# Adaptive-norm modulation: weights as the stationary operand of one-column matmuls, sums straight into PSUM columns

**Profiler page.** How to read it: one execution, slowest core, us unless ns; L and a number is a source line. 1 busy time by engine, 2 the same in 40 slices (tenths; PEclk the granted TensorE clock), 3 DMA queues, 4 the chain that set the end, 5 groups by cost and what they waited for, 6 DMA issues and landing times.

```text
span 1733.8 us, 34333 instructions
## 1 busy us (share of the span) xinstructions
PE 1653.8 (95%) x11657; PEld 1528.1 (88%) x11657; DVE 1177.9 (68%) x2369; ACT 922.7 (53%) x1713; POOL 435.5 (25%) x344
## 2 busy tenths in 40 slices
PE   7999989999999988999999999999999999999998
PEld 5999778888988868988999999989999988888886
DVE  4785378887445557458646999979888755555554
ACT  2765523333445555456445444479898755555554
POOL 3000042442000000500004777776565400000000
PEclk9999989999999999999999999999999999999999
DMA  9655301012834324533754555555444466666663
GB/s 300 217 179 184 121 25 50 24 48 81 260 98 146 122 86 126 172 98 122 187 114 117 166 169 169 169 159 146 132 137 135 153 196 192 192 192 192 194 192 132
DMA packets 211809, 255.54 MB, mean 147 GB/s; under 512 B 15912, under 2 KB 193804, under 8 KB 211724
## 3 DMA queue, kind: packets, MB, share of 16 engines
q1 hardware_dynamic: 211723, 254.39, 48.5%
HBM read 253.29 MB, written 1.05 MB: 147 GB/s over the span
## 4 chain that ended last, share of the span: by engine, by line
PE 74%; DVE 12%; issue 5%; DMA 4%; ACT 3%; SPq 2%; DVEq 1%; ACTq 0%
PE ps L2042 21%; PE ps L2576 20%; PE ps L2558 9%; DMA raw<-in_u_experts 3%; PE ps L2546 3%; PE ps L2062 2%; DVE raw L1813 2%; PE ps L2198 2%; PE ps L2289 2%; PE ps L2209 2%; PE ps L2210 2%; SPq L547 1%; PE ps L2130 1%; PE ps L2356 1%; DVE w_lo L1253 1%
## 5 line engine op out<-in xcount | busy, mean ns | idle before, releaser
L675 POOL TENSOR_TENSOR w_lo<-raw,w_hi 128x1024 fp32r<-128x1024 f32 x128 | 307.4, 2405 | 335.3 <-ACT w_hi L1131 335.3
L2042 PE MATMUL ps<-x_hi,w_hi 128*128 128x256 f32 x1088 | 312.9, 288 | 7.6 <-DVE x_lo L1361 3.1
L2042 PE MATMUL ps<-x_lo,w_hi 128*128 128x256 f32 x1088 | 308.4, 283 | 0.0
L2042 PE MATMUL ps<-x_hi,w_lo 128*128 128x256 f32 x1088 | 308.3, 283 | 0.0
L2001 DVE TENSOR_TENSOR w_lo<-raw,w_hi 128x1024 fp32r<-128x1024 f32 x124 | 152.0, 1226 | 143.3 <-ACT w_hi L1231 143.3
L1231 ACT ACTIVATE w_hi<-raw 128x1024 fp32r<-128x1024 f32 x124 | 131.6, 1061 | 167.9 <-PE ps L2576 167.9
L2042 PEld LDWEIGHTS ps<-x_hi,w_hi 128*128 128x128 f32 x1088 | 209.3, 192 | 11.8 <-issue 5.1
L2042 PEld LDWEIGHTS ps<-x_lo,w_hi 128*128 128x128 f32 x1088 | 209.5, 193 | 0.3 <-issue 0.2
L2042 PEld LDWEIGHTS ps<-x_hi,w_lo 128*128 128x128 f32 x1088 | 209.2, 192 | 0.0
L1131 ACT ACTIVATE w_hi<-raw 128x1024 fp32r<-128x1024 f32 x128 | 134.9, 1054 | 119.9 <-DVE raw L1813 119.8
L2521 PE MATMUL ps<-x_hi,w_hi 128*128 128x256 f32 x576 | 166.7, 289 | 10.3 <-ACT arena L1153 10.0
(11 more groups left out here) (394 smaller groups left out, 3850.7 us busy)
## 6 DMA issues: line engine op xcount, KB each, us to landing
raw<-in_u_experts SPq DMA_DIRECT2D x512, 128.0 KB, 2.7
raw<-in_v_experts SPq DMA_DIRECT2D x128, 512.0 KB, 4.3
arena<-in_ada_w SPq DMA_DIRECT2D x22, 1024.0 KB, 5.5
raw<-in_a_w_in SPq DMA_DIRECT2D x12, 1024.0 KB, 5.3
arena<-in_a_w_in SPq DMA_DIRECT2D x12, 1024.0 KB, 5.3
raw<-in_b_w_in SPq DMA_DIRECT2D x8, 1024.0 KB, 5.5
arena<-in_b_w_in SPq DMA_DIRECT2D x8, 1024.0 KB, 5.6
raw<-in_w_in SPq DMA_DIRECT2D x8, 1024.0 KB, 5.5
```

The source lines that it names most:

```text
L675: pool.tensor_tensor(UTL[e], UT[e % 2], UTH[e].bitcast(F32), ALU.subtract).then_inc(utl_ready, 1)
L2042: ins = mm(o[:, b * S:b * S + S], w[:, slot, kk, b * P:b * P + P], xx[:, (kk + turn) % KC, :], start=(kk == 0 and n == 0), stop=(kk == k - ...
```

**Starting point.**

| | before |
| --- | --- |
| median of 3 runs (lowest to highest) | 1738.24 us (1735.53 to 1739.29) |
| profiled execution: its time, its span | 1735.53 us, 1733.8 us |
| granted TensorE clock, mean | 0.991 |
| busy share of the span: PE, PEld, DVE, ACT, POOL | 95%, 88%, 68%, 53%, 25% |
| chain that ended last, by engine | PE 74%, DVE 12%, issue 5%, DMA 4%, ACT 3% |

**Reference program.**

```python
def first_block(x, c, norm_w, ada_w, ada_b, a_w_in, ...):      # x (1, 256, 1024), c (1, 1024)
    cond = jax.nn.silu(c)
    for i in range(DEPTH):                                     # 2
        mod = cond @ ada_w[i] + ada_b[i]
        shift, scale, gate = jnp.split(mod[:, None, :], 3, axis=-1)
        h = rmsnorm(x, norm_w[i]) * (1 + scale) + shift
        ...
            y = gdn_mixer(h, a_w_in[j], ...)                   # begins with h @ a_w_in
        ...
        x = x + gate * y
```

**Modification.** The operands of the modulation products change places: a 128 x 128 block of the `ada_w` tile is stationary, and one column of the condition moves, so that two output columns per tile land in `MODS`, 16 columns of one PSUM bank, in the layout that the norm needs. `to_columns` and its scratch are gone, and VectorE reads the shift and scale from PSUM. Tile 6 joins tile 2 and half of tile 7 in being summed by VectorE first. Tiles 5 and 6 of `ada_w` are loaded ahead of the first `a_w_in` tile. The broadcast `CONDR` is made later, for the gate rows alone, and semaphore counts follow.

```diff
--- before.py
+++ after.py
@@ -343,12 +343,12 @@
         ROWS = [ps[6], ps[7]]
         OS = [[XX[p_][g_][:, 0:256] for g_ in range(2)] for p_ in range(2)]
         VS = [[XX[p_][g_][:, 256:512] for g_ in range(2)] for p_ in range(2)]
-        DIAG = two(at(26880, 256))
         GATEW = [at(4096 + 2048 * u, 2048).rearrange("p (k n) -> p k n", k=KC) for u in range(4)]
 
         ADA_W = RAW + GATEW
         ada_in = raw_in + [gate_in, fn_in, wg_in, sk_in]
         COND8 = AR[0:8, T0 + 256:T0 + 384]
+        MODS = ps[6][:, 0:16]
 
         aq = T0 + 4096
         aSQ, aRN = at(aq, 512), at(aq + 512, 512)
@@ -461,10 +461,10 @@
             ada(2)
             ada(3)
             sp.dma_start(X, x.rearrange("b (a p) n -> p (b a) n", p=P)).then_inc(x_in, 16)
-            ada(4)
+            for u in range(4, 7):
+                ada(u)
             load(T_AIN, 0, 0, a_w_in[0], 0)
-            for u in range(5, 8):
-                ada(u)
+            ada(7)
             load(T_AIN, 0, 1, a_w_in[0], TW)
             sp.wait_ge(cond_ready, 1)
             sp.dma_start(rowf, attn_sinks).then_inc(rows_in, 16)
@@ -636,7 +636,7 @@
                     pool.tensor_tensor(RAW[2][:, kk, :], RAW[2][:, kk, :], condT[:, kk:kk + 1].broadcast_to([P, TW]),
                                        ALU.mult).then_inc(mod_sum, 1)
                 for half, done in ((4, 8), (2, 12), (1, 14)):
-                    pool.wait_ge(mod_sum, 15 * i + (24 + done))
+                    pool.wait_ge(mod_sum, 15 * i + (20 + done))
                     for kk in range(half):
                         pool.tensor_tensor(RAW[2][:, kk, :], RAW[2][:, kk, :], RAW[2][:, kk + half, :],
                                            ALU.add).then_inc(mod_sum, 1)
@@ -751,7 +751,7 @@
 
             def high(k):
                 if k % 4 < 2:
-                    act.wait_ge(mod_sum, 20 + k % 4 + k // 2 + 1)
+                    act.wait_ge(ada_free, 6 + k % 4 + k // 2 + 1)
                 else:
                     act.wait_ge(xhi_ready, k // 4 + 1)
                 act.activation(XHI[:, k, :], H[:, k, :], ACT.Copy).then_inc(nt_h, 1)
@@ -1296,47 +1296,28 @@
                     v.scalar_tensor_tensor(X[:, t, :], X[:, t, :], rstd[:, t:t + 1], w, ALU.mult, ALU.mult).then_inc(nt_row, 1)
 
             v.sem_inc(bank_free, 2)
-            v.sem_inc(ada_free, 2)
+            v.sem_inc(ada_free, 6)
+            v.wait_ge(cols_T, 2)
+            v.tensor_copy(COLS, ps[2][:, 0:238]).then_inc(cols_ready, 1)
             v.wait_ge(cond_ready, 1)
-            v.tensor_copy(CONDR[:, :, :], condT.unsqueeze(2).broadcast_to([P, KC, P])).then_inc(cond_ready, 1)
-            sums = [0]
-
-            def weighted_sum(n, blocks):
+
+            def weighted_sum(n, blocks, done):
 
                 w, first = ADA_W[n], blocks[0]
                 v.wait_ge(ada_in[n], 16)
                 v.tensor_scalar(w[:, first, :], w[:, first, :], condT[:, first:first + 1], None, ALU.mult).then_inc(mod_sum, 1)
-                sums[0] += 1
-                for kk in blocks[1:]:
-                    v.wait_ge(mod_sum, sums[0])
+                for j, kk in enumerate(blocks[1:]):
+                    v.wait_ge(mod_sum, done + j + 1)
                     v.scalar_tensor_tensor(w[:, first, :], w[:, kk, :], condT[:, kk:kk + 1], w[:, first, :],
                                            ALU.mult, ALU.add).then_inc(mod_sum, 1)
-                    sums[0] += 1
-
-            def to_columns(n):
-
-                v.wait_ge(raw_free, 4 + n + 1)
-                if n:
-                    v.wait_ge(mod_sum, sums[0])
-                v.tensor_tensor(DIAG, two(ps[n % 2][:, 0:TW]), bcast(ident, 2), ALU.mult).then_inc(ada_free, 1)
-                v.wait_ge(ada_free, n + 3)
-                v.tensor_reduce(MC[:, 2 * n:2 * n + 2], DIAG, AX_X, ALU.add).then_inc(mod_sum, 1)
-                sums[0] += 1
-
-            to_columns(0)
-            v.wait_ge(cols_T, 2)
-            v.tensor_copy(COLS, ps[2][:, 0:238]).then_inc(cols_ready, 1)
-            weighted_sum(2, range(8))
-            for n in (1, 2, 3):
-                to_columns(n)
+
+            weighted_sum(2, range(8), 0)
+            v.tensor_copy(CONDR[:, :, :], condT.unsqueeze(2).broadcast_to([P, KC, P])).then_inc(cond_ready, 1)
             v.wait_ge(x_in, 16)
             v.sem_inc(x_ready, 1)
             norm(0)
-            to_columns(4)
-            to_columns(5)
-            weighted_sum(7, range(4, 8))
-            to_columns(6)
-            to_columns(7)
+            weighted_sum(6, range(8), 8)
+            weighted_sum(7, range(4, 8), 16)
 
             def modulation(l, shift, scale, n):
 
@@ -1346,15 +1327,15 @@
                 v.wait_ge(mod_cols, n + 2)
                 v.tensor_tensor(NSC[:, l, :], NSC[:, l, :], COLS[:, CN + 8 * l:CN + 8 * l + 8], ALU.mult).then_inc(mod_cols, 1)
 
-            v.wait_ge(mod_sum, 20)
+            v.wait_ge(mod_T, 1)
             v.wait_ge(cols_ready, 1)
-            modulation(0, MC[:, 0:8], MC[:, 8:16], 0)
+            modulation(0, MODS[:, 0:8], MODS[:, 8:16], 0)
             v.wait_ge(mod_cols, 3)
 
             def scaled(k):
                 v.wait_ge(nt_T, k // 2 + 1)
                 v.tensor_scalar(H[:, k, :], bo_block(k), NSC[:, 0, k:k + 1], NSH[:, 0, k:k + 1],
-                                ALU.mult, ALU.add).then_inc(mod_sum, 1)
+                                ALU.mult, ALU.add).then_inc(ada_free, 1)
 
             def low(k):
                 v.wait_ge(nt_h, k + 1)
@@ -1372,7 +1353,7 @@
             v.wait_ge(lo_ready, 1)
             lo(T_AIN, 0, 1)
             lo(T_AIN, 0, 2)
-            v.wait_ge(mod_T, 1)
+            v.wait_ge(mod_T, 2)
             v.wait_ge(rows_in, 16 * 8)
 
             def gates(l, banks):
@@ -2078,37 +2059,41 @@
             pe.transpose(ps[2][:, 0:8], COND8, ident[0:8, 0:8]).then_inc(cols_T, 1)
 
             def modulation(n, blocks):
-                pe.wait_ge(ada_in[n], 16)
-                pe.wait_ge(ada_free, n + 1)
-                for kk in blocks:
-                    ins = mm(ps[n % 2][:, 0:TW], CONDR[:, kk, :], ADA_W[n][:, kk, :], start=(kk == 0), stop=(kk == KC - 1))
+                for cc in range(2):
+                    for kk in blocks:
+                        ins = mm(MODS[:, 2 * n + cc:2 * n + cc + 1], ADA_W[n][:, kk, cc * P:cc * P + P], condT[:, kk:kk + 1],
+                                 start=(n == 0 and cc == 0 and kk == 0), stop=(kk == KC - 1), skip_group_check=True)
                 return ins
 
             def summed_modulation(n, first, done):
                 pe.wait_ge(mod_sum, done)
-                pe.wait_ge(ada_free, n + 1)
-                return mm(ps[n % 2][:, 0:TW], ones, ADA_W[n][:, first, :], start=(first == 0), stop=True)
-
-            pe.wait_ge(cond_ready, 2)
+                for cc in range(2):
+                    ins = mm(MODS[:, 2 * n + cc:2 * n + cc + 1], ADA_W[n][:, first, cc * P:cc * P + P], ones[:, 0:1],
+                             start=False, stop=True, skip_group_check=True)
+                return ins
+
+            pe.wait_ge(cond_ready, 1)
+            pe.wait_ge(ada_in[0], 16)
             modulation(0, range(8)).then_inc(raw_free, 1)
             pe.wait_ge(vec_in, 16 * 14)
             pe.transpose(ps[2][:, 0:128], S1, ident)
             pe.transpose(ps[2][:, 128:128 + VEC_ROWS], S2[0:VEC_ROWS, :], ident[0:VEC_ROWS, 0:VEC_ROWS]).then_inc(cols_T, 1)
+            pe.wait_ge(ada_in[1], 16)
             modulation(1, range(8)).then_inc(raw_free, 1)
-            summed_modulation(2, 0, 9).then_inc(raw_free, 1)
-            modulation(3, range(8)).then_inc(raw_free, 1)
-            modulation(4, range(8)).then_inc(raw_free, 1)
+            summed_modulation(2, 0, 8).then_inc(raw_free, 1)
+            for n in (3, 4, 5):
+                pe.wait_ge(ada_in[n], 16)
+                modulation(n, range(8)).then_inc(raw_free, 1)
             pe.wait_ge(cols_ready, 1)
             norm(0)
-            modulation(5, range(8)).then_inc(raw_free, 1)
-            modulation(6, range(8)).then_inc(raw_free, 1)
-            modulation(7, range(4))
-            summed_modulation(7, 4, 18).then_inc(raw_free, 1)
+            summed_modulation(6, 0, 16).then_inc(raw_free, 1)
+            pe.wait_ge(ada_in[7], 16)
+            modulation(7, range(4)).then_inc(raw_free, 1)
+            summed_modulation(7, 4, 20).then_inc(mod_T, 1)
             x_round[0] = 0
             columns_tile(T_AIN, 0, 0)
             pe.wait_ge(rows_in, 16 * 8)
             pe.wait_ge(ada_free, 10)
-            pe.wait_ge(mod_sum, 24)
             pe.wait_ge(nt_h, KC)
             mm(ps[5][:, 0:16], ones[0:1, :], rowf, start=True, stop=True).then_inc(mod_T, 1)
             for kk in range(KC):
@@ -2125,6 +2110,8 @@
                 ins = pe.transpose(ps[3][:, 16 * j:16 * j + 16], BG[0:16, j * 128:j * 128 + 128], ident[0:16, 0:16])
             ins.then_inc(tail_tr, 1)
             pe.wait_ge(bank_free, 2 + T_AOUT - N_ADA)
```

(4 more changed lines are left out.)

**Effect.** Slower: a run takes 0.63% more time than it did.

The kernel with the change takes 1749.24 us (median of 4 runs, 1746.51 to 1750.89) against 1738.31 us before (median of 4 runs too): ratio 1.0063, 95% interval 1.0045 to 1.0082. It is slower by 0.6%, 10.9 us. The profiled execution has a span of 1743.7 us, against 1733.8.

A forecast was written before the change was run, and what follows sets the result against it. The prediction took the arrival of the weights to bound the start; earlier columns, less half clock and cold start, summed to between -1.7 and 0 us, likeliest near -0.7, giving 1737.6 us, range 1734.5 to 1742.5.

The forecast's parts named there:

- the arrival of the last tile: At the kernel's start: the last `ada_w` tile can be summed only from 35.49 us on, expected unchanged.
- 2.7 us for a tile: TensorE's modulation products: 32 one-column matmuls at about 0.085 us each at full clock, against 3.72 us before.
- one-column matmuls don't lift the clock: Modulation tiles: 5.3 us each against 3.1 us loading, columns at 42.8 us, kernel about 1742 us; slower had chance 0.21.
- half clock for the last tile: Tile 7's 16 matmuls on TensorE: 2.7 us from 35.5 us, columns ready at about 38.9 us.
- a longer cold start: First projection on TensorE: gives back a further 0.3 us.
- the detour over the identity: Before the norm's modulation: two steps of 0.42 us, which the change removes.
- GpSimd's subtraction on the first projection tile: Low part of the first weight tile: should be done by 38.9 us, barely in time.

**Why the prediction was wrong.**

The forecast was 1737.6 us, no change, with 1734.5 to 1742.5 us as the range; measured were 1749.24 us, 10.9 us slower than before.

**The step that failed.** The prediction let the start wait for the arrival of the last tile, since TensorE would need only 2.7 us for a tile, at the full clock, and so have no backlog. In fact a tile took 6.85 us at half clock, and TensorE, not the loads, set the start: the tile was there at 35.9 us, and TensorE came to it at 46.0 us.

**The main cause.** The swap makes the start of the kernel a long run of products with one moving column, and TensorE's clock stayed at half, 1.2 GHz, in the 35 us in which it did almost nothing else. A modulation tile took 6.85 us instead of 3.72 us, more than the 3.2 us in which a tile is loaded (before the change tile 4 was there at 22.83 us and tile 7, four loads later, at 35.49 us), so the backlog grew and the first projection product started at 50.55 us instead of 41.62 us. With 128 moving columns in the same products (and the loads in the old order) the kernel took 1737.70 us, with one column 1749.45 us: 11.75 us by the width, with the banks and reads that go with it. The width costs next to nothing in time otherwise, as 32 matmuls with 128 columns took 3.75 us at the full clock, against 3.6 us at the 0.112 us of a one-column matmul.

**The rival that came true.** The prediction named it: "one-column matmuls don't lift the clock", with about 1742 us, inside a chance of 0.21 for slower. The mechanism was right and its price too small: it had the shift and scale ready at 42.8 us, and the last sums ended at 48.4 us. It should also have had more weight. The trace before showed a first modulation tile of 6.07 us against 3.63 us for the second, so TensorE began at half clock:

```profile
6.63 6.07 PE L2084 MATMUL ps<-raw,cond_rows 128*128 128x256 f32 x16 [3.90 <-DMA raw<-in_ada_w]
...
12.74 3.63 PE L2084 MATMUL ps<-raw,cond_rows 128*128 128x256 f32 x16
```

In that kernel the clock rose during the products of 256 columns, and the change took these away. The Trainium skill's page "TensorE: Matmul & The Clock Gate", section "What's actually happening", says of the clock: "the default state is throttled, and activity releases the throttle." This case's traces agree with the start at half clock, by the 6.07 us of the first tile. But the changed kernel's TensorE was busy without a pause and stayed at half clock; and with 13 products of 128 columns put ahead, the first one-column tile took 4.42 us, and then the clock fell to 0.50 while TensorE was busy for 8.00 of 8 us.

**The mis-sized term.** I took 0.085 us for a one-column matmul at the full clock, from four that took 0.50 us together, and so 2.7 us for a tile. Four are too few: 0.085 us comes out only when the last one's modelled duration, 0.25 us, is taken off, while the next instruction began 0.38 us after the first of the four. Sixteen in a row took 1.79 us of the chain, 0.112 us each, so a tile is 3.6 us at the full clock and 6.85 us at half, where I had 5.3 us. The swap therefore saves next to nothing even at the full clock: 3.6 us with one column and 3.75 us with 128, against 3.72 us for the old tile with 16 matmuls of 256 columns.

**The wrong use of the clock.** I let the clock fall only after pauses of TensorE, and priced half clock for the last tile, 1.1 us, and for the start of the projection, 0.3 us. There was no pause: TensorE was busy from 6.69 to 48.4 us. The record of the granted clock read 1.00 over that time, because it shows 1.00 until the first change that it holds. The norm's transposes, the same in both kernels, gave the clock away with 3.65 us instead of 1.94. With the pause after it, the first projection tile lost 0.7 us, where the prediction had 0.3 us for a longer cold start.

**What was right.** The arrival of the last tile moved by only 0.4 us (35.49 us before, 35.90 us after), and the detour over the identity, 0.9 us, is gone. Neither mattered, since TensorE reached the last sums at 47.8 us.

**What was missed besides.** The prediction took the new order of the loads as free, and asked only whether GpSimd's subtraction on the first projection tile would be done in time. It was, at 39.38 us instead of the 38.9 us predicted, well before the first product at 50.55 us, but it now falls together with VectorE's first step on the last modulation tile, which takes 3.63 us instead of 0.35 and ends 0.15 us after GpSimd. The Trainium skill's page "SBUF — State Buffer", section "SBUF: two separate sides", calls the port pair that the two engines share an exclusive lock: a VectorE operation in a 2-port mode or with two SBUF inputs and a GpSimd operation get it for a whole instruction, whichever starts first, and the other fully blocks. The five traces in which this step met the subtraction agree: it ended 0.14 to 0.15 us after the subtraction each time. Not every VectorE operation is held up: in the kernel before with the new order of loads and tile 6 summed by VectorE, a multiplication of a PSUM bank with the identity and a reduction ran beside the subtraction in 0.42 us each, as they do elsewhere. In the changed kernel this is hidden behind TensorE: with the old order of the loads it took 1749.45 us, the same. It shows once the clock is right, mostly as a first product that starts 2.7 us later (44.33 us against 41.62) and a first projection tile that takes 8.6 us instead of 7.8, as more of it runs at half clock: with 128 columns the new order took 1742.59 us (ratio to before 1.0020, 1.0008 to 1.0033) and the old order 1737.70 us (0.9999, 0.9984 to 1.0014); the two intervals just overlap, and the traces decide. The order and the VectorE sum of tile 6 without the swap took 1741.70 us, ratio 1.0020 (1.0007 to 1.0033); the order alone 1739.41 us, ratio 1.0010 (1.0000 to 1.0021). How the 3 us of that pair divide isn't settled by these times. In their traces, where the first layer's output projection begins, the kernel with both is 4.1 us behind the one before and the kernel with the order alone 3.4 us.

**What to carry to other kernels.**

Before a matrix-vector product is turned so that the matrix is stationary and one column moves, look at what lifts and holds TensorE's clock in that stretch; if nothing wide runs beside it, move 128 equal columns instead of one, which took nearly the same time at the full clock (3.75 us a tile against 3.6) and here lifted the clock within the first tile. When a cause is found, take it away and compare with the kernel before: here a second loss of about 4 us came to light only then. When a load is moved, follow what its arrival starts on GpSimd, and whether a short VectorE step on the critical path falls into it.

**What the runs showed of the hardware that was not expected.**

- One-column fp32 products, weight load after weight load, left a half clock at half and let a full one fall. In the changed kernel they came every 0.213 us for 35 us, and every 0.112 us once 3.5 us of transposes with 128 columns had gone by. In another execution of the same work with the old order of loads the clock was still at half behind those transposes: the 16 matmuls took 3.55 us instead of 1.93.
- After such work the clock also fell sooner: TensorE's last one-column matmul ended at 48.4 us, and the clock fell at 49.3 us. Before the change its last products of 256 columns ahead of the pause ended at 38.5 us, and the clock fell at 42.2 us.
- A VectorE step of 0.35 us with a single tensor input took 2.59, 2.87 and 3.63 us when it met a GpSimd subtraction of 4.5 us, each time ending 0.14 to 0.15 us after it. Two steps of 0.42 us, one reading PSUM and one a reduction, ran beside the same subtraction at their usual length.
- The granted clock of a trace read 1.00 up to its first recorded change, at half clock too: in one execution until past 57 us, with products every 0.213 us that come every 0.12 us at the full clock.
